# Sampled NSA attention: three sequences in flight in one order of pieces, cache pages requested by SyncE

### Which function is being tuned?

```python
def sample_mixer(proj, layer, cache_nsa, cache_win, ..., page_table, cmp_pool, tbl_nsa, tbl_dil):
    past = cache_nsa[layer, page_table].reshape(db, past_len, 4, NSA_KV_HEADS, NSA_HEAD_DIM)
    full = jnp.concatenate([past, kv6[:, :, :4].astype(past.dtype)], 1)
    kc = compress(full[:, :, 0], cmp_pool[0])
    vc = compress(full[:, :, 1], cmp_pool[1])
    kb = to_blocks(full[:, :, 2])
    vb = to_blocks(full[:, :, 3])
    o_c, o_s = nsa_cmp_sel(q_n, q_pos, kc, vc, kb, vb, tbl_nsa)
    o_w = window_sample(q_n, kv6[:, :, 4], kv6[:, :, 5], cache_win, tbl_nsa)
    o_nsa = nsa_merge(o_c, o_s, o_w, gate)

def nsa_cmp_sel(q, q_pos, kc, vc, kb, vb, tbl):
    s = jnp.einsum('bqhgd,bnhd->bhgqn', q, kc) * scale + tbl[:, :, t5_bucket(dist_c)]
    p_c, _ = masked_softmax(s, dist_c >= 0)
    o_c = jnp.einsum('bhgqn,bnhd->bqhgd', p_c, vc)
    imp = jnp.einsum('bhgqn,ns->bhqs', p_c, overlap)
    imp = jnp.where(causal, jnp.where(forced, FORCED_SCORE, imp), NEG)
    _, top_idx = lax.top_k(imp, min(SEL_TOP_N, n_sel))
    ...   # s2: scores of the keys of the chosen blocks, with bias
    p_s, _ = masked_softmax(s2, (dist_s >= 0)[:, :, None])
    o_s = jnp.einsum('bhgqk,bhqkd->bqhgd', p_s, vg)
    return o_c, o_s
```

### What was edited?

Sequences are handled in rounds from -1 to 7. In round n, TensorE works on the selected branch of sequence n, the compressed and window branches of n+1 and the pooling of n+2, the latter cut into six parts that are put between the others; the loops are unrolled. Scores are made in halves of 256 keys in one bank's turn. The block mask is added to the bias ahead of the scores, and one VectorE instruction adds it and takes the maximum. The query block is used in place. Pages are requested by SyncE with page numbers loaded into registers from a table in SBUF, the pooled half (2 KB of each row) as soon as the pooling that used it before is done, the selected half after the last values of the sequence before it in that buffer; sequence 1 is requested in whole rows, and sequence 0 as before. The 24 requests for gates move from SyncE to ScalarE.

```diff
-        pt_i = R.sb("pt_i", [P, P], I32, ctx=ctx)
...
-        qbd_all = R.sb("qbd_all", [P, DB, 2, P], ctx=ctx)
+        qbd = R.sb("qbd", [P, DB, 2, P], ctx=ctx)
...
-        kts = [in_xt(1024).rearrange("p (a c) -> p a c", a=2) for _ in range(2)]
+        kts = [in_xt(512).rearrange("p (a c) -> p a c", a=2) for _ in range(2)]
         win = [in_xt(2048).rearrange("p (j c) -> p j c", j=4) for _ in range(2)]
-        pts = [in_xt(512) for _ in range(2)]
-        qbd = R.sb("qbd", [P, 2, P], ctx=ctx)
...
-        CK = ("sel0", "cmp", "sel1", "sel2", "sel3", "win")
-        CR = 64
...
+        NPIECE = 6
...
+        def steps(it):
+
+            sel = [("sel", it, h) for h in range(8)] if it >= 0 else []
+            other = [("cmp", it + 1), ("win", it + 1, 0), ("win", it + 1, 1)] if it + 1 < DB else []
+            return sel[0:2] + other[0:1] + sel[2:8] + other[1:3]
...
-                def gather(it, bb):
-                    nb = 2 * it + bb
-                    eng.wait_ge(s["pg_free"], nb + CR)
-                    eng.tensor_copy(idx[:, bb, :], idx_all[:, bass.ds(16 * nb, 16)]).then_inc(s["idx_slot"], 1)
-                    eng.wait_ge(s["idx_slot"], nb)
-                    eng.tensor_tensor(spare[:, 0:1], neg1, neg1, ALU.add)
-                    for g in range(N_PAGES):
-                        gather_page(R, eng, pages[bb], g, idx[:, bb, g:g + 1], pg_in[bb])
-                eng.sem_inc(s["pg_free"], CR + 1)
-                eng.wait_ge(s["set"], 2)
+                eng.wait_ge(s["set"], 1)
                 gather_even_pages(R, eng, pages[0], PAGES_FIRST, N_PAGES)
-                gather(0, 1)
-                with eng.Fori(1, DB // 2) as it:
-                    for bb in range(2):
-                        gather(it, bb)
 
             @block.sync
             def _(eng):
+                def load_win(n):
+                    eng.dma_start(win[n % 2].rearrange("p j c -> p (j c)"),
+                                  I["cache_nsa_win"][0, n:n + 1].rearrange("b (p j) k h d -> p (b j k h d)", j=4)).then_inc(s[f"win_in{n % 2}"], 16)
+
+                def page(n, g):
+                    return eng.value_load(R.page_of[0:1, 16 * n + g:16 * n + g + 1], min_val=0, max_val=I["cache_nsa"].shape[1] - 1)
+
+                def load_cmp(m):
+                    eng.wait_ge(s["comp"], m - 1)
+                    for g in range(N_PAGES):
+                        src = I["cache_nsa"][0, bass.ds(page(m, g), 1), :, 0:2].rearrange("n t a h d -> (n t) (a h d)")
+                        eng.dma_start(pages[m % 2][:, g, 0:512], src).then_inc(s[f"cmp_in{m % 2}"], 16)
...
-                eng.wait_ge(s["set"], 1)
-                for h in range(NH):
-                    r0 = 32 * (h // G) + 4 * (h % G)
-                    eng.dma_start(gates[r0:r0 + 4, :, :], R.proj[SEQ:TOK, C_GATE + 3 * h:C_GATE + 3 * h + 3].rearrange("(b q) c -> q b c", q=DS)).then_inc(s["gate_in"], 16)
-                with eng.Fori(0, DB // 2) as it:
-                    for bb in range(2):
-                        nb = 2 * it + bb
-
-                        eng.wait_ge(s["pg_free"], nb + CR)
-                        eng.dma_start(win[bb].rearrange("p j c -> p (j c)"),
-                                      I["cache_nsa_win"][0, bass.ds(nb, 1)].rearrange("b (p j) k h d -> p (b j k h d)", j=4)).then_inc(s[f"win_in{bb}"], 16)
+                load_win(0)
+                for g in range(N_PAGES):
+                    src = I["cache_nsa"][0, bass.ds(page(1, g), 1)].rearrange("n t a h d -> (n t) (a h d)")
+                    eng.dma_start(pages[1][:, g, :], src).then_inc(s["second_in"], 16)
+                load_win(1)
+                load_cmp(2)
+                for m in range(2, DB):
+                    if m + 1 < DB:
+                        load_cmp(m + 1)
+                    eng.wait_ge(s["v_ps"], prob_no["winn", m - 2] + 1)
+                    load_win(m)
+                    eng.wait_ge(s["v_ps"], prob_no["seln", m - 2] + 1)
+                    for g in range(N_PAGES):
+                        src = I["cache_nsa"][0, bass.ds(page(m, g), 1), :, 2:4].rearrange("n t a h d -> (n t) (a h d)")
+                        eng.dma_start(pages[m % 2][:, g, 512:1024], src).then_inc(s[f"sel_in{m % 2}"], 16)
...
-                def compress(it, bb):
-                    nb = 2 * it + bb
-                    pe.wait_ge(s["kc_ready"], done(nb - 1))
-                    for c in range(4):
-                        pe.wait_ge(pg_in[bb][c], 64 * it + 64)
-
-                    def pooled(g, c, k, first):
-                        r0, n = 32 * c, 31 if c == 3 else 32
+                def compress(n, piece):
+                    if piece == 0:
+                        if n:
+                            pe.wait_ge(s["kc_ready"], n)
+                        if n == 0:
+                            for c in range(4):
+                                pe.wait_ge(R.even_pages[c], 64)
+                        elif n == 1:
+                            pe.wait_ge(s["second_in"], 256)
+                        else:
+                            pe.wait_ge(s[f"cmp_in{n % 2}"], 256 * (n // 2))
+                    todo = [(4 * c + 4 if c < 3 else 12, c, k, k == 0) for k in range(8) for c in range(4)]
+                    todo += [(4 * c + gg, c, k, False) for gg in range(4) for k in range(8) for c in range(4) if c < 3 or gg]
+                    todo = todo[len(todo) * piece // NPIECE:len(todo) * (piece + 1) // NPIECE]
...
+                def turn(key):
+                    u = turn_no[key]
+                    n = key[1]
+                    bank = kt_b[u % 2]
...
+                def score(key):
+                    u, n = turn_no[key], key[1]
+                    half = key[2] % 2 if key[0] != "cmp" else 0
+                    grp = group_no[("sel", n, key[2] // 2) if key[0] == "sel" else key[0:2]]
+                    w = P - 1 if key[0] == "cmp" else HC
+                    pe.wait_ge(s["kt_ready"], u + 1)
+                    if half == 0 and grp >= 2:
+                        pe.wait_ge(s["s_read"], grp - 1)
                     for pr in range(2):
-                        last = pe.matmul(s_b[k % 2][64 * pr:64 * pr + 64, 0:width(k)], qbd[:, pr, 64 * pr:64 * pr + 64], kts[k % 2][:, pr, 0:width(k)],
+                        last = pe.matmul(s_b[grp % 2][64 * pr:64 * pr + 64, HC * half:HC * half + w], qbd[:, n, pr, 64 * pr:64 * pr + 64], kts[u % 2][:, pr, 0:w],
                                          start=True, stop=True)
...
-                with pe.Fori(0, DB // 2 - 1) as it:
-                    before(it, 0)
-                    compress(it, 1)
-                    after(it, 0)
-                    before(it, 1)
-                    compress(it + 1, 0)
-                    after(it, 1)
-                last_it = DB // 2 - 1
-                before(last_it, 0)
-                compress(last_it, 1)
-                after(last_it, 0)
-                before(last_it, 1)
-                after(last_it, 1)
-                pe.wait_ge(s["fin"], CR + DB)
+                pe.wait_ge(s["setup"], 4 * G + 1)
+                for it in range(-1, DB):
+                    b, c = it + 1 if it + 1 < DB else None, it + 2 if it + 2 < DB else None
+                    todo = steps(it)
+
+                    def step(i):
+                        if i < len(todo):
+                            score(todo[i])
+                        if i + 2 < len(todo):
+                            turn(todo[i + 2])
+
+                    def piece(x):
+                        if c is not None:
+                            compress(c, x)
+
+                    turn(todo[0])
+                    turn(todo[1])
+                    if it < 0:
+                        step(0)
+                        new_scores(it)
+                        prob("cmp", b)
+                        step(1)
+                        step(2)
+                        importance(b)
+                        values("cmp", b)
+                        over_group(b)
+                        for x in range(NPIECE):
+                            piece(x)
+                    else:
+                        for i in range(3):
+                            step(i)
+                        piece(0)
+                        step(3)
+                        step(4)
+                        piece(1)
+                        new_scores(it)
+                        if b is not None:
+                            prob("cmp", b)
+                        step(5)
+                        step(6)
+                        if b is not None:
+                            importance(b)
+                            values("cmp", b)
+                        piece(2)
+                        step(7)
+                        step(8)
+                        if b is not None:
+                            over_group(b)
+                        step(9)
+                        step(10)
+                        for x in range(3, NPIECE):
+                            piece(x)
```

(239 more changed lines are left out.)

256 lines of the change are left out of this document (65 added, 191 removed).

### What does the profiler show before the change?

One profiled execution on the slowest core, in us unless ns is written; L12 is line 12 of the kernel. 1 busy time (PEld: TensorE's weight loads), 2 busy tenths in 40 slices (PEclk: granted clock), 3 DMA queues, 4 the chain that ended last, 5 costly groups with the idle time before them and its releaser, 6 DMA issues. The chain is left out here.

```text
span 2767.2 us, 42720 instructions
## 1 busy us (share of the span) xinstructions
PE 2301.0 (83%) x17664; PEld 1524.8 (55%) x17664; DVE 810.4 (29%) x1904; ACT 492.8 (18%) x1236; POOL 482.6 (17%) x710
## 2 busy tenths in 40 slices
PE   7699999999999975667668848998999948999940
PEld 2287888888888863445445535444444624444420
DVE  1222111121112202223323347775242330111108
ACT  1000000000000002333312336654000001111111
POOL 1000111011100123433220014553000011122100
PEclk9679999999999996888878979999999769999975
DMA  9946778768786655755389544535854447888653
GB/s 355 336 153 248 293 284 311 273 228 298 268 301 255 240 184 206 268 190 230 138 274 363 152 125 127 160 143 178 285 190 142 182 163 296 312 341 316 254 196 126
DMA packets 182405, 649.32 MB, mean 235 GB/s; under 512 B 32901, under 2 KB 51173, under 8 KB 154496
## 3 DMA queue, kind: packets, MB, share of 16 engines
q1 hardware_dynamic: 135160, 427.83, 43.7%
q0 software_dynamic: 44032, 208.76, 20.2%
q10 hardware_dynamic: 3024, 9.96, 1.0%
HBM read 705.94 MB, written 158.49 MB: 312 GB/s over the span
## 5 line engine op out<-in xcount | busy, mean ns | idle before, releaser
L3163 PE MATMUL bank<-weights,hsT 128*64 128x512 f32 x512 | 229.8, 603 | 11.7 <-DMA weights<-in_w_gate_up,gidx 10.9
L2406 PE MATMUL bank<-weights 128*128 128x512 f32 x512 | 232.0, 614 | 7.4 <-DMA weights<-in_w_o 7.4
L3164 PE MATMUL bank<-weights,hsT 128*64 x512 | 229.7, 602 | 0.0
L548 PE MATMUL bank<-weights 128*128 128x256 f32 x960 | 214.9, 382 | 0.5 <-ACT proj_stage L613 0.5
L548 PE MATMUL bank<-even_pages,weights 128*128 128x256 f32 x960 | 215.2, 382 | 0.0
L548 PE MATMUL bank<-even_pages 128*128 128x256 f32 x960 | 211.6, 381 | 1.7 <-issue 1.7
L548 PEld LDWEIGHTS bank<-even_pages,weights 128*128 128x128 f32 x960 | 179.9, 190 | 48.4 <-issue 12.6
L548 PEld LDWEIGHTS bank<-weights 128*128 128x128 f32 x960 | 181.9, 191 | 37.4 <-issue 13.1
L548 PEld LDWEIGHTS bank<-even_pages 128*128 128x128 f32 x960 | 181.1, 190 | 38.8 <-issue 14.8
L2406 PEld LDWEIGHTS bank<-weights 128*128 128x128 f32 x512 | 100.2, 198 | 132.1 <-issue 132.0
L3163 PEld LDWEIGHTS bank<-weights,hsT 128*64 128x64 f32 x512 | 69.8, 139 | 127.9 <-issue 124.3
(11 more groups left out here) (521 smaller groups left out, 3341.3 us busy)
## 6 DMA issues: line engine op xcount, KB each, us to landing
weights<-in_w_gate_up SPq DMA_DIRECT2D x32, 2048.0 KB, 9.6
weights<-in_w_in SPq DMA_DIRECT2D x60, 1024.0 KB, 14.0
out<-in_cache_dil POOLq DMA_DIRECT2D x28, 2044.0 KB, 11.8
weights<-in_w_ada SPq DMA_DIRECT2D x43, 1024.0 KB, 9.0
weights<-in_w_ada SPq DMA_DIRECT2D x16, 2048.0 KB, 19.7
weights<-in_w_o SPq DMA_DIRECT2D x16, 2048.0 KB, 9.9
wd<-in_w_down SPq DMA_DIRECT2D x16, 2048.0 KB, 8.5
proj_stage<-in_w_ada SPq DMA_DIRECT2D x21, 1024.0 KB, 6.3
```

Of the source, the lines that this page charges most:

```text
L548: last = pe.matmul(bank[q][i][:, 0:HB], a[:, k, q, :], b[:, k, :], start=(start and k == 0), stop=(k == 7), skip_group_check=True)
L2406: mm = pe.matmul(u_bank[u % 5][:, :], R.xt[:, k, t * P:(t + 1) * P], R.ring[:, sl + k // 8, k % 8, :], start=(k == 0), stop=(k == KT - 1))
L3163: pe.matmul(gu_bank[HALF:P, :], hsT[j % 2][:, k, HALF:P], R.ring[:, 2 * (j % 2) + half, k % 8, :], start=(k == 0), stop=(k == KT - 1))
L3164: last = pe.matmul(gu_bank[0:HALF, :], hsT[j % 2][:, k, 0:HALF], either(R.weights, slot, GU, k * BLK), start=(k == 0), stop=(k == KT - 1))
```

### How fast was the old version?

| | |
|---|---|
| Median of 3 launches | 2772.07 us (2771.12 to 2773.83) |
| Profiled execution | 2769.07 us |
| Its span in the trace | 2767.2 us |
| Mean granted TensorE clock | 0.902 of full |
| PE (matmul) busy | 2301.0 us, 83% |
| DVE busy | 810.4 us, 29% |
| ACT busy | 492.8 us, 18% |
| POOL busy | 482.6 us, 17% |
| Moved by DMA | 649.32 MB, mean 235 GB/s |

### Did it help?

The kernel now needs 1.5% less time.

The changed kernel takes 2732.70 us, median of 4 launches (2727.78 to 2736.77), against 2771.60 us in the same comparison: a ratio of 0.9852, 95% interval 0.9834 to 0.9871, or 38.9 us less. The profiled execution took 2732.34 us, span 2730.6 us.

What follows compares the result with a forecast made beforehand. It took one sequence's serial order to bound, SyncE's requests as the other bound. 34.5 us a sequence instead of 39.8, over about eight, gave net about -42 us: 2729 us, range 2690 to 2775.

Steps and rivals of the forecast that it cites:

- the serial order of one sequence: Sampled NSA stage: scores, bias, softmax, transposes, values run serially and bound its 39.8 us a sequence, with one sequence's pooling as only filler.
- the stall on arriving pages: Sampled NSA stage: pooling stalls 23.9 us on arriving pages, the smaller part beside GpSimd's 140.3 us wait for a free buffer.
- VectorE's wait for scores: Sampled NSA stage: VectorE waits 80.5 us for scores, given as evidence that one sequence's serial order bounds.
- 28 us of work and 5 to 7 us of waits at a round's end, 34.5 us a sequence: Changed NSA stage: 28 us of TensorE work plus 5 to 7 us of remaining round-end waits gives an estimated 34.5 us a sequence.
- The other bound is SyncE: SyncE's 33 requests a sequence take 13 us at 0.40 us each without register loads; at 0.8 us each, 40 us, gain gone.
- The strongest way to end slower: SyncE's load and request together cost 1.4 us, requests take 46 us a sequence, six such rounds give about 2810 us; slower 0.11.
- A prologue round and a drain: Start and end of the NSA stage: these cost a few us more than the shorter first sequence returns.
- Net about -42 us: NSA stage: 5.3 us saved on each of about eight sequences is 42 us; net also put at about -42 us.

### Why was the prediction right, and where its terms were off?

The main cause of the 38.9 us is the new order of work together with the earlier release of the page buffers. In the old order a sequence took 41.6 us in steady state, and the path that closed on itself ran through a page buffer: it was freed whole when a sequence ended, 28.1 to 29.5 us later the next pages were in and the pooling began, the pooling took 6.6 to 7.9 us, and the selected branch's values behind it 5.8 to 6.3 us. One such turn in the kernel before (the end of a sequence, the first request, the pooling, the next end):

```profile
1193.13 0.28 DVE L2018 SCALAR_TENSOR_TENSOR o_all<-bank,small,o_all 128x64 f32 x1 [9.08 <-PE bank L1784]
1194.37 0.97 POOL L1581 DMA_INDIRECT even_pages<-in_cache_nsa,idx  x1 [0.25 <-issue]
...
1221.20 6.98 PE L1703 MATMUL bank<-even_pages,ws 128*32 128x64 f32 x284 [8.21 <-DMA even_pages<-in_cache_nsa,idx]
1228.39 0.53 PE L1703 MATMUL bank<-even_pages,ws 128*32 128x64 f32 x20 [0.20 <-issue]
...
1234.72 0.28 DVE L2018 SCALAR_TENSOR_TENSOR o_all<-bank,small,o_all 128x64 f32 x1 [17.85 <-PE bank L1784]
```

In four of the six steady sequences TensorE stood 7.8 to 8.2 us for these pages. In the other two (those that end at 1193.13 and 1275.91 us) its own work reached the pooling at about the time at which the pages were in. The new order pools a sequence two ahead, and asks for the pooled half of its pages as soon as a pooling has freed that half and SyncE gets to it, not when a whole sequence has ended. The round that has its pages in time takes 28.2 us, the four that wait for them 37.1 us on average.

Two parts were run apart. With SyncE's requests alone in the old order, for whole buffers, the kernel took 2773.58 us, a ratio of 1.0004 (0.9990 to 1.0019), and a sequence 41.7 us: a faster request gave nothing. With the whole pooling behind the last scores the changed kernel took 2739.83 us. The intervals of the ratios (0.9856 to 0.9919 and 0.9834 to 0.9871) just overlap, and the steady rounds are no longer (36.2 us), so the cutting up of the pooling is worth at most some us, at the start. Not run apart are the release by halves in the old order, the branches of several sequences side by side, and VectorE's fused maxima. How the gain splits between these three stays open. Some bounds: without the waits for pages, 32.0 us over six sequences, the old order would come to about 36 us a sequence, an estimate. The separate maximum and mask addition over 2048 columns took VectorE 2.3 us each.

- *No engine is full, and the serial order of one sequence bounds; the stall on arriving pages is the smaller part.* No engine is full: right, and an order that ran more side by side was what gained. But for four of six steady sequences the trace does not show the pages as the smaller part: the serial path led through them, as above. VectorE's wait for scores, named as the sign of the serial order, did not shrink: 80.5 us in the stage before, 99.8 us after.
- *28 us of work and 5 to 7 us of waits at a round's end, 34.5 us a sequence.* The value is not far from the measured 31.9 us on average, but it is not made of this. The waits at the end are small: rounds 2 to 5 took 30.0 us on average with constant page numbers, and 28.9 us with SyncE and GpSimd sharing the requests. What fills the steady rounds up to 37.1 us is 7.4 us of waiting for pooled halves in mid-round.
- *The other bound is SyncE, 13 us without register loads, and 0.8 us for a load would use up the gain.* This step had the cause and did not put it into the sum. A request takes 0.52 to 0.62 us with a constant page number, not 0.40, and 1.08 us with a register load. 33 of these are 35.6 us: SyncE is the bound of rounds 2 to 5. With constant numbers the kernel takes 2710.37 us, with the requests for pooled halves on GpSimd 2706.00 us, so that bound costs 22 to 27 us by the medians, 21 to 25 by the ratios to before. Nor would 40 us a round have used up the gain: with every page number loaded twice four rounds were bound, so 3 us more in each, an estimate, would be 12 us of 38.9.
- *The strongest way to end slower: 1.4 us a request, about 2810 us.* Borne out in kind. With two loads a request takes 1.58 us and the kernel 2800.05 us (one launch), slower than before. Requests times their price do give the round (52 us, measured 53.9 us on average); six bound rounds was too many.
- *A prologue round and a drain cost a few us more than the shorter first sequence returns.* Mis-sized by far: the first sequence ends 20.3 us later after the stage's start than before. 6.0 us of it is the first pooling, which starts 20.4 us in, not 14.4. Sequence 1's pages are now requested beside the last six of sequence 0, and with SyncE's requests in the old order it started late too, 23.1 us in. The rest is work of the next two sequences that now stands ahead of sequence 0's values: TensorE is busy for 50.9 us up to that point in place of 38.2. This work is moved and not added, so it is missing from the seven rounds behind it.
- *Net about -42 us.* The prediction's own terms give less: 42 us is the gain per sequence alone, and the few us of prologue and drain were not taken off. The stage gave -57.1 us over seven rounds and +20.3 us ahead of them, -37.0 us in all with its ends. A drawback and a gain that were both sized too small made up for one another, so that 2729 us came so close to 2732.70 is in good part luck. The range, 2690 to 2775 us, would also have held with no gain at all.

The Trainium skill, page "DMA: Bandwidth & Descriptors", section "Latency and other measured facts", gives a floor of about 600 ns for a `tensor_load`. It does not say whether that covers a register loaded from a table in SBUF. If it does, the runs differ: the second load of a pair added 0.50 us, and the measurement decides. The Trainium skill, page "DMA: Bandwidth & Descriptors", section "Specifications", asks for transfers of 512 B or more for full rate. No run here has page packets near that size; those of 2 KB moved at 309 to 327 GB/s in rounds with shares of 0.90 to 0.93.

### What carries over to other kernels?

Count the requests of an issuing engine and price each with its register load before a transfer is split in two: here 33 times 1.08 us filled a round of 37 us on an engine for which the page shows no busy time. When such an engine binds, sharing the requests with an idle engine is worth as much as removing the loads (2706.00 and 2710.37 us), and only then does a finer order on TensorE pay in the steady rounds: the interleaved pooling was worth 14.1 us with page requests on two engines, and no clear difference with them on one. Before an order is called serial, follow the buffer too: when it is freed, when its next contents are asked for, and when they are in. Here that took 28 of 41.6 us. Work moved ahead of the first result of a pipeline, and a later start, have to be priced by themselves; here the first result came 20.3 us later, against 57.1 us gained behind it.

### What did the runs show of the hardware?

- A request for 128 rows of 2 KB took SyncE 0.52 to 0.62 us with a constant page, 1.08 us with a page number from a register, 1.58 us with two loads. On GpSimd one with a register load came every 1.14 us, of which 0.54 us are the request:

```profile
1190.63 0.54 POOL L1686 DMA_DIRECT2D even_pages<-in_cache_nsa  x1 [0.60 <-issue]
1191.78 0.54 POOL L1686 DMA_DIRECT2D even_pages<-in_cache_nsa  x1 [0.61 <-issue]
```

- A wait in mid-round costs more than its length. The changed kernel's first pooling piece behind the wait, and the second one 5 us later (TensorE's timeline, 50 matmuls each), and the windows of the two (the clock is the third number from the end):

```profile
1166.11 1.67 PE L1738 MATMUL bank<-even_pages,ws 128*32 128x64 f32 x50 [7.00 <-DMA even_pages<-in_cache_nsa]
...
1171.12 1.09 PE L1738 MATMUL bank<-even_pages,ws 128*32 128x64 f32 x50
...
1166.11:1167.70 1.59, 1.59 (x50) 1.43 (x50) 0.00 (x0) 0.00 (x0) 0.00 (x0) 0.50 0.90 309
1171.12:1172.20 1.08, 1.08 (x53) 0.99 (x54) 0.23 (x2) 0.60 (x1) 0.00 (x0) 1.00 1.00 376
```

The granted clock was 1.00 of 2.4 GHz when TensorE fell idle at 1159.1 us and 0.50, 1.2 GHz, when it went on at 1166.1 us; it was back at 1.00 by 1171 us. The same work took 1.67 us at the lower level and 1.09 us at the higher.

The granted clock of the rounds goes the same way: 0.71 to 0.79 in rounds of 54 to 56 us, 0.86 to 0.91 in those of 36 to 38 us, 0.94 to 1.00 in those of 29 to 31 us, with the same work.
